# Fine levels of a linear attention on their diagonal blocks, and a new order of copies and differences in a differential attention

## What was changed

In the differential attention ScalarE now copies the four transposed tiles and VectorE the two later ones, one unit behind. VectorE's difference is cut in two: the scalar factors come first, then the copy of the unit before and the maximum of part 2u+3, and only then the difference itself. TensorE's order is as it was.

In the linear attention level 0 and levels 3 to 7, whose blocks all lie within 32 tokens, are computed as 32 x 32 blocks on the diagonal, into two banks each, gathered with narrow masks in a tile `diag`, and put into attnT at the end, two blocks by ScalarE and two by VectorE. Level 7 uses the keys without decay. The states' share is spread over the last two levels on TensorE. Levels 1 and 2 are as they were.

```diff
@@ -1113,11 +1117,11 @@
             act.activation(prob[u % 2][:, comp, :], flat[:, o:o + NALL], ACT.Exp, bias=neg_max[u % 2][:, comp:comp + 1],
                            accum_out=diff_total[:, u, comp:comp + 1]).then_inc(S("diff_exp"), 1)
 
-        def later_tiles(u):
-            b = full(act, ("tB", u))
+        def first_tiles(u):
+            b = full(act, ("tA", u))
             if u >= 2:
                 full(act, ("pv", u - 2))
-            act.activation(probT[u % 2][:, 4:NTA, :], ps[:, b, 0:2 * P].rearrange("p (t q) -> p t q", t=2), ACT.Copy).then_inc(S("probT_b"), 1)
+            act.activation(probT[u % 2][:, 0:4, :], ps[:, b, :].rearrange("p (t q) -> p t q", t=4), ACT.Copy).then_inc(S("probT_a"), 1)
 
         def outputs(u):
             h, qt = pairs[u]
...
@@ -1133,10 +1137,10 @@
         exps(0, 1)
         last = len(pairs) - 1
         for u in range(len(pairs)):
+            if u:
+                first_tiles(u - 1)
             if u < last:
                 exps(u + 1, 0)
-            if u:
-                later_tiles(u - 1)
             if u >= 2:
                 outputs(u - 2)
             if u < last:
...
@@ -1151,7 +1155,7 @@
             if u == 4:
                 meanwhile()
         act.activation(root_first[:, :], c("eps"), ACT.Sqrt)
-        later_tiles(last)
+        first_tiles(last)
         outputs(last - 1)
         outputs(last)
 
...
@@ -1197,13 +1201,16 @@
             dve.tensor_reduce(neg_max[u % 2][:, comp:comp + 1], flat[:, r * 1024:r * 1024 + NALL], AX, ALU.max, negate=True)\
                .then_inc(S("neg_max"), 1)
 
-        def difference(u):
+        def factors(u):
             dve.wait_ge(S("diff_exp"), 2 * u + 2)
-            i, p = inv[u % 2], prob[u % 2]
+            i = inv[u % 2]
             mark("diff_step", dve.reciprocal(i[:, 0:1], diff_total[:, u, 1:2]))
             settle(dve, "diff_step")
             mark("diff_step", dve.scalar_tensor_tensor(out=i[:, 1:2], in0=diff_total[:, u, 0:1], scalar=lam[:, 4:5], in1=i[:, 0:1],
                                                        op0=ALU.mult, op1=ALU.mult))
+
+        def difference(u):
+            i, p = inv[u % 2], prob[u % 2]
             settle(dve, "diff_step")
             dve.scalar_tensor_tensor(out=p[:, 0, :], in0=p[:, 1, :], scalar=i[:, 1:2], in1=p[:, 0, :], op0=ALU.mult, op1=ALU.add)\
                .then_inc(S("prob_ready"), 1)
...
@@ -1213,16 +1220,22 @@
         values_vector(dve, *chunks_a[-1][:2])
         context_keys(dve, HEADS - 1)
         maximum(2)
+        def later_tiles(u):
+            if u >= 2:
+                full(dve, ("pv", u - 2))
+            b = full(dve, ("tB", u))
+            dve.tensor_copy(probT[u % 2][:, 4:NTA, :], ps[:, b, 0:2 * P].rearrange("p (t q) -> p t q", t=2)).then_inc(S("probT_b"), 1)
+
         for u in range(len(pairs)):
-            difference(u)
+            factors(u)
+            if u:
+                later_tiles(u - 1)
             if u + 1 < len(pairs):
                 maximum(2 * u + 3)
-            if u >= 2:
-                full(dve, ("pv", u - 2))
-            b = full(dve, ("tA", u))
-            dve.tensor_copy(probT[u % 2][:, 0:4, :], ps[:, b, :].rearrange("p (t q) -> p t q", t=4)).then_inc(S("probT_a"), 1)
+            difference(u)
             if u + 2 < len(pairs):
                 maximum(2 * u + 4)
+        later_tiles(len(pairs) - 1)
         mark("diff_step", dve.scalar_tensor_tensor(out=diff_eps[:, :], in0=diff_total[:, :, 0], scalar=EPS, in1=diff_total[:, :, 0],
                                                    op0=ALU.mult, op1=ALU.mult))
         for i in range(2):
...
@@ -1277,10 +1290,29 @@
 
         return t.rearrange("p (n two s) -> p n two s", two=2, s=s)
 
-    def gla_level(pe, li, banks=range(4)):
-
-        q, k = (lq[li % 2], lk[li % 2]) if li else (gqx[:, :, :].rearrange("p c n -> p (c n)"), gkx[:, :, :].rearrange("p c n -> p (c n)"))
-        for b in banks:
+    fine_bank = {0: 0, 3: 4, 4: 6, 5: 4, 6: 6, 7: 4}
+
+    def level_done(li):
+        return ("level", li, 1 if li in fine_bank else 3)
+
+    def gla_level(pe, li):
+
+        q = lq[li % 2] if li else gqx[:, :, :].rearrange("p c n -> p (c n)")
+        k = lk[li % 2] if 0 < li < len(LEVELS) else gkx[:, :, :].rearrange("p c n -> p (c n)")
+        if li in fine_bank:
+            for half in range(2):
+                claim(pe, fine_bank[li] + half, ("level", li, half))
+            for u in range(2 * NT):
+                for half in range(2):
+                    rows = slice(64 * half, 64 * half + 64)
+                    for o in range(0, P, 32):
+                        at = (u % 2) * N + (u // 2) * P + o
+                        mm = pe.matmul(ps[o:o + 32, fine_bank[li] + half, u * 32:u * 32 + 32], k[rows, at:at + 32], q[rows, at:at + 32],
+                                       start=True, stop=True)
+                    if u == 2 * NT - 1:
+                        mm.then_inc(bank_full(fine_bank[li] + half), 1)
+            return
+        for b in range(4):
             at_bank = b + 4 * (li % 2)
             claim(pe, at_bank, ("level", li, b))
             rows = slice(64 * (b % 2), 64 * (b % 2) + 64)
...
@@ -1358,16 +1390,17 @@
             mm.then_inc(bank_full(4 + pair), 1)
 
         for li in range(1, len(LEVELS) + 1):
-            if li == len(LEVELS):
+            if li == len(LEVELS) - 1:
                 pe.wait_ge(S("qe_ready"), 2)
                 read(pe, ("u", len(directions) - 1, 4))
                 from_states(0)
+            if li == len(LEVELS):
+                from_states(1)
             pe.wait_ge(S("lq_ready"), li)
-            pe.wait_ge(S("lk_ready"), li)
+            if li < len(LEVELS):
+                pe.wait_ge(S("lk_ready"), li)
             gla_level(pe, li)
-        from_states(1)
-        for b in range(4):
-            read(pe, ("level", len(LEVELS), b))
+        pe.wait_ge(S("diag_ready"), 4)
         within(0)
         within(1)
         within(2)
...
@@ -1408,6 +1441,10 @@
                .then_inc(bank_empty(b), 1)
 
         def level_decay(li):
+            if li == len(LEVELS):
+                act.wait_ge(S("level_sums"), 4 * (li - 1) + 2)
+                act.activation(lq[li % 2][:, :], lq[li % 2][:, :], ACT.Exp, scale=GATE_SCALE).then_inc(S("lq_decay"), 1)
+                return
             for sums, t, done in ((2, lk[li % 2], "lk_decay"), (4, lq[li % 2], "lq_decay")):
                 act.wait_ge(S("level_sums"), 4 * (li - 1) + sums)
                 act.activation(t[:, :], t[:, :], ACT.Exp, scale=GATE_SCALE).then_inc(S(done), 1)
...
@@ -1449,6 +1485,11 @@
 
         split_slots(act, firsts["mix1"] + 1)
 
+        read(act, ("level", len(LEVELS), 0))
+        read(act, ("level", len(LEVELS), 1))
+        for o in (0, 32):
+            act.activation(attnT[o:o + 32, :, :, o:o + 32], diag[o:o + 32, :, :, :], ACT.Copy).then_inc(S("diag_ready"), 1)
+
         def output_high(h):
             act.wait_ge(S("og_t"), h + 1)
             act.activation(hh[:, h, :], t1[h % 2][:, 0:N], ACT.Copy).then_inc(S("og_hi"), 1)
...
@@ -1503,13 +1544,14 @@
         q = gqx[:, :, :].rearrange("p c n -> p (c n)")
 
         def attention(li):
-            mask = ca("levels", li * P, (li + 1) * P).unsqueeze(1).unsqueeze(1).broadcast_to([P, 2, 2, P])
-            for b in range(4):
+            at = 32 * (li - COARSE if li else 0)
+            mask = ca("fine", at, at + 32).unsqueeze(1).unsqueeze(1).broadcast_to([P, NT, 2, 32])
+            for half in range(2):
                 if li:
-                    read(dve, ("level", li - 1, b))
-                at_bank = full(dve, ("level", li, b))
-                got = ps[:, at_bank, :].rearrange("p (t h i) -> p t h i", t=2, h=2)
-                to = attnT[:, 2 * (b // 2):2 * (b // 2) + 2, b % 2::2, :]
+                    read(dve, ("level", li - 1 if li > COARSE + 1 else 0, half))
+                at_bank = full(dve, ("level", li, half))
+                got = ps[:, at_bank, 0:2 * NT * 32].rearrange("p (t c i) -> p t c i", t=NT, c=2)
+                to = diag[:, :, half::2, :]
                 if li == 0:
                     ins = dve.tensor_tensor(to, got, mask, ALU.mult)
                 else:
...
@@ -1520,14 +1562,15 @@
 
             s = LEVELS[li - 1]
             if li >= 3:
-                full(dve, ("level", li - 2, 3))
+                full(dve, level_done(li - 2))
             fw, bw = halves(cumx[:, 0, :], s), halves(cumx[:, 1, :], s)
             to_q, to_k = halves(lq[li % 2][:, :], s), halves(lk[li % 2][:, :], s)
             shape = [P, 2 * N // (2 * s), s]
             mid_f = fw[:, :, 0, s - 1:s].broadcast_to(shape)
             mid_b = bw[:, :, 1, 0:1].broadcast_to(shape)
-            mark("level_sums", dve.tensor_tensor(to_k[:, :, 0, :], mid_f, fw[:, :, 0, :], ALU.subtract))
-            mark("level_sums", dve.tensor_tensor(to_k[:, :, 1, :], mid_b, bw[:, :, 1, :], ALU.subtract))
+            if s > 1:
```

(21 more changed lines are left out.)

## The computation

```python
def diff_attend(q, k_all, v_all, lam):
    def one_block(qb):                       # 128 queries
        s = jnp.einsum('bhqcd,bhkcd->bhcqk', qb, k_all).astype(jnp.float32) * (DIFF_DH ** -0.5)
        p = jax.nn.softmax(s, axis=-1)
        a = (p[:, :, 0] - lam.astype(jnp.float32) * p[:, :, 1]).astype(v_all.dtype)
        return jnp.einsum('bhqk,bhkd->bhqd', a, v_all)

def gla_chunk_scan(q, k, v, g, s0):
    def step(state, inp):
        qc, kc, vc, gc = inp
        cum = jnp.cumsum(gc, axis=2)
        o_inter = jnp.einsum('bhcd,bhde->bhce', qc * jnp.exp(cum), state)
        rel = cum[:, :, :, None, :] - cum[:, :, None, :, :]
        decay = jnp.exp(jnp.where(mask[:, :, None], rel, -jnp.inf))
        attn = jnp.einsum('bhid,bhjd,bhijd->bhij', qc, kc, decay)
        o = o_inter + jnp.einsum('bhij,bhje->bhie', attn, vc)
        ...

def gla_bidir(q, k, v, g_f, g_b, s0_f, s0_b):   # the sum of a forward and a backward scan
```

## The kernel as it stood

| what | value |
|---|---|
| median of 3 runs | 2075.94 us (2074.49 to 2076.79) |
| the profiled execution's own time | 2078.38 us |
| its span | 2076.4 us |
| TensorE busy with matmuls | 1976.8 us (95%) |
| VectorE, ScalarE, GpSimd busy | 929.1, 745.2 and 706.1 us |
| chain that ended last, by engine | PE 86%, DVE 7%, ACT 3%, issue 2% |
| line 441 (the weight streams) in that chain | 75% |

### One profiled run, no edit

The page is one execution under the profiler, slowest core; times in us unless marked ns, Lnnn a source line. Parts: engine busy times, 40 slices in busy tenths (PEclk is TensorE's granted clock), DMA queues, the critical chain, the costliest instruction groups (busy, mean ns, idle before and its releaser), DMA issues.

```text
span 2076.4 us, 25531 instructions
## 1 busy us (share of the span) xinstructions
PE 1976.8 (95%) x9954; PEld 1561.8 (75%) x9954; DVE 929.1 (45%) x1358; ACT 745.2 (36%) x1235; POOL 706.1 (34%) x296
## 2 busy tenths in 40 slices
PE   7999988799999999999999989889999999999998
PEld 5787857687888888788888867656876768888886
DVE  2642586844444420444443334676776522332102
ACT  4533364533322311432322134546255432323222
POOL 1421110423444444344444433220421343444442
PEclk9999998879999999999999999999999999999999
DMA  7751110013444442334445422200210222232231
GB/s 309 299 210 41 42 62 1 21 41 104 150 146 147 161 173 91 112 132 146 147 149 194 173 77 82 71 32 21 92 62 31 82 81 82 100 94 98 92 100 61
DMA packets 60125, 223.60 MB, mean 108 GB/s; under 512 B 6800, under 2 KB 7056, under 8 KB 58256
## 3 DMA queue, kind: packets, MB, share of 16 engines
q1 hardware_dynamic: 59472, 220.13, 30.7%
q10 hardware_dynamic: 576, 2.43, 0.3%
HBM read 220.43 MB, written 2.10 MB: 107 GB/s over the span
## 4 chain that ended last, share of the span: by engine, by line
PE 86%; DVE 7%; ACT 3%; issue 2%; DMA 1%; SPq 0%; POOL 0%; DVEq 0%; ACTq 0%
PE ps L441 75%; DVE neg_max L1197 1%; PE ps L587 1%; DMA mod_w<-mod_w 1%; PE ps L2231 1%; ACT w_hi L454 1%; PE ps L1052 1%; PE ps L2402 1%; PE ps L2423 0%; PE ps L1071 0%; PE ps L2253 0%; PE ps L974 0%; PE ps L2411 0%; DVE ps L693 0%; DMA raw<-stream 0%
## 5 line engine op out<-in xcount | busy, mean ns | idle before, releaser
L1820 POOL TENSOR_TENSOR w_lo<-raw,w_hi 128x1024 fp32r<-128x1024 f32 x276 | 668.1, 2421 | 1295.9 <-ACT w_hi L454 696.0
L441 PE MATMUL ps<-hh,w_hi 128*128 128x512 f32 (+1 forms) x1512 | 605.3, 400 | 21.2 <-DVE hl L679 8.8
L441 PE MATMUL ps<-hl,w_hi 128*128 128x512 f32 (+1 forms) x1512 | 595.9, 394 | 0.0
L441 PE MATMUL ps<-hh,w_lo 128*128 128x512 f32 (+1 forms) x1512 | 595.2, 394 | 0.0
L441 PEld LDWEIGHTS ps<-hh,w_hi 128*128 128x128 f32 (+1 forms) x1512 | 287.7, 190 | 94.7 <-issue 30.3
L441 PEld LDWEIGHTS ps<-hh,w_lo 128*128 128x128 f32 (+1 forms) x1512 | 287.5, 190 | 62.4
L441 PEld LDWEIGHTS ps<-hl,w_hi 128*128 128x128 f32 (+1 forms) x1512 | 288.0, 190 | 58.1
L1793 ACT ACTIVATE w_hi<-raw 128x1024 fp32r<-128x1024 f32 x126 | 133.8, 1062 | 478.0 <-PE ps L441 478.0
L507 DVE SCALAR_TENSOR_TENSOR mod_raw<-mod_raw,cond_ada 128x1024 f32<-128x1024 f32 x72 | 118.1, 1642 | 245.6 <-DMA mod_raw<-late 245.6
L441 PE MATMUL ps<-act_hi,w_hi 128*128 (+1 forms) x528 | 208.8, 396 | 0.0
L441 PE MATMUL ps<-act_lo,w_hi 128*128 (+1 forms) x528 | 208.8, 396 | 0.0
(11 more groups left out here) (432 smaller groups left out, 2340.7 us busy)
## 6 DMA issues: line engine op xcount, KB each, us to landing
raw<-stream SPq DMA_DIRECT2D x284, 512.0 KB, 3.3
mod_raw<-late SPq DMA_DIRECT2D x72, 512.0 KB, 4.4
early_raw<-early SPq DMA_DIRECT2D x32, 512.0 KB, 6.4
mod_w<-mod_w SPq DMA_DIRECT2D x8, 1024.0 KB, 20.1
xT<-xT SPq DMA_DIRECT2D x2, 1024.0 KB, 6.3
xT<-xT ACTq DMA_DIRECT2D x2, 1024.0 KB, 6.3
out<-fin SPq DMA_DIRECT2D x8, 256.0 KB, 2.2
csta<-csta SPq DMA_DIRECT2D x1, 1344.0 KB, 5.7
```

What stands on the lines that cost most here:

```text
L441: mm = pe.matmul(out, w, r, start=first and i == 0, stop=last and i == 2)
L1820: pool.tensor_tensor(lo[:, :], raw[n % RING][:, :], hi[:, :].bitcast(F32), ALU.subtract)\
```

## Measured

New time over old: 1.0141, so slower.

The changed kernel takes 2106.48 us (median of 4 runs, 2102.77 to 2107.94) against 2075.72 us before: a ratio of 1.0141, 95% interval 1.0128 to 1.0155, 30.8 us slower. The profiled execution's span is 2105.5 us.

What follows compares the result with a forecast made beforehand. The prediction took a loop in the differential attention, closing within one unit at 5.66 us instead of 3.84, to bound its period. Its terms: 2075.94 + 22 + 5 - 7 = 2096 us, range 2084 to 2120.

Steps and rivals of the forecast that it cites:

- The circle: Differential attention: difference, transposes, scores, maximum and next difference wait on each other within one unit, 5.66 us; plus 22 us.
- The clock: Differential attention: some units may pay more because TensorE's granted clock falls after a thin stretch; plus 5 us.
- The swap of the copies: Differential attention: VectorE copies two tiles instead of four, which takes some 0.3 us from it.
- The compact levels: Linear attention: masked copies at a quarter of the elements take 0.7 us instead of 2.58 a level; minus 7 us.
- ScalarE's path: Linear attention: subtractions and ScalarE's exponential take over as limit, leaving 1 us of 1.9 gained per level.

Runs made afterwards that it cites:

- the compact levels alone: The changed kernel with the differential attention as before the change, keeping only the 32 x 32 blocks in the linear attention: 2067.26 us, ratio 0.9957.

## Review

### Why the prediction was right, and one term too small

The prediction was 2096 us with a range of 2084 to 2120, 90% for slower; 2106.48 us were measured, against 2075.72 before. Main cause: VectorE's difference of a unit was put behind the maximum of the next unit's second scores, and TensorE issues those scores only behind work that needs the difference of the unit before. This closed a dependence within one unit. The period went from 3.84 to 5.68 us, and to 7.3 us where TensorE, idle for 1.97 us in the unit, ran part of it at a granted clock of 0.50. With this order alone the kernel before took 37.5 us more; with the order put back in the changed kernel the time fell from 30.8 us above the kernel before to 5.2 us above it.

- **The circle and its period were right.** The prediction added the pieces of the path (2.12 us from the first transposes to the scores, 1.56 for these, 0.96 for the maximum, 1.02 for the difference) to 5.66 us; 5.68 were measured at the full clock. It counted 22 us for that. From the first difference to the fifteenth passed 58.35 us before (268.47 to 326.82); fourteen periods of 5.68 are 79.5 us, so 21 us more. In a variant in which the clock stayed at 1.00 (next point) they took 82.02 us, 24 us more.
- **The clock was the term that was sized wrong.** The prediction added 5 us. In the changed kernel the same stretch took 96.48 us (268.08 to 364.56), 17 us above fourteen periods of 5.68. Eight of the last eleven of these periods took 7.3 us at a mean granted clock of 0.77, together 13 us. With eight more transposes a unit, whose result is written over, TensorE's gap fell from 1.97 to 0.95 us, the clock stayed at 1.00, the stretch took 82.02 us, and the kernel was 13 to 16 us faster. So 14.5 of the 17 us came with the lower clock, and 2.5 with other waits of the early units. The right sign came from one slice before the change (TensorE busy 2.05 us of 4, then a granted clock of 0.67 in the next 4 us). The size would have been nearer had the prediction asked what a unit costs at the lower level: transposes, values and scores are about 3.7 us of TensorE in a unit and nearly all of them are in the circle, so what they lose at the lower clock is paid in full (1.6 us in a long unit). In the Trainium skill, page "TensorE: Matmul & The Clock Gate", Part 1 (The HAM clock gate), the clock has just two levels, 1.2 GHz after idleness and 2.4 GHz when busy. The trace agrees: in slices of 1 us the granted clock of a long unit is 0.50 in the middle and 1.00 at its end, so 0.77 is a mean over both levels, and the values take 2.77 us there and 1.50 in a short unit.
- **The swap of the copies was named as a small gain, and it is a loss.** The prediction took some 0.3 us a unit off VectorE for it, gave it no term of its own in the sum, and did not follow ScalarE's order. In the changed kernel VectorE was not the bound. With the order put back the period was 4.54 us and not 3.8: by the chain, ScalarE's copy of the four tiles stands behind the exponential, and TensorE's last transposes, and with them the next scores, wait for it. That kernel is 15.1 us slower than the one with the compact levels alone. Only 5 us of this are the steady units. The other 11 us lie in the first seven periods, where ScalarE has other work that now stands ahead of that copy: TensorE waits up to 2.8 us for it, and in one of these periods, of 7.78 us, the granted clock is 0.56. In the changed kernel most of this is hidden, since only the longest circle counts: the order alone costs 37.5 us, order and swap together 30.8 + 9.9 = 40.7 us, a difference of 3 us that is not clear of the noise.
- **The compact levels gain, 9.9 us instead of 7, but not where they were expected to.** The prediction took 1 us from each of four levels, as if ScalarE's path were the next limit. From VectorE's multiplication of level 5 to that of level 6 passed 5.98 us before and 5.80 us after, so only 0.2 us were gained. The masked copies lost 1.8 us, but GpSimd's multiplication, which the prediction left out, still began 2.4 us after VectorE's of the level before had ended, and took 2.4 us. VectorE's now started while GpSimd's was running (448.53 beside 447.38 to 449.74) and took 2.28 us, where it took 1.24 behind it. The gain is elsewhere. Level 0 takes TensorE 1.5 us and not 5.0, and from its start to the next weight stream pass 6.7 us and not 10.7. From level 4 to level 5 pass 6.3 us instead of 7.6. The last multiplication starts 4.6 us after the one before it instead of 6.0, and from its start to the products with attnT pass 7.7 us instead of 11.4.
- **The terms close.** By the two traces the fourteen periods took 38.1 us more, the fifteenth 1.6 more (at a mean granted clock of 0.67), and the linear attention with the work between its levels 10.2 less; the start of the first difference is 0.4 us earlier. Together that is 29.1 us, and so is the difference of the two profiled spans (2105.5 and 2076.4 us). The profiled executions themselves took 2107.31 and 2078.38 us, 28.9 apart; the 2 us up to the 30.8 of the medians are the spread between executions.

What is not settled is how the steady units would run with the order put back and the copy placed elsewhere in ScalarE's order; no kernel tried it. That the copy's place behind ScalarE's other work makes up the 15.1 us was read from the traces and not tested alone.

### What to carry to other kernels

Before an instruction is moved behind another on a busy engine, follow what the other one waits for through every engine's order, back to the moved one: if it comes back within one turn of the loop, the period is the sum of that path and no longer the busiest engine's time. When such a path adds idle time on TensorE, price its work at both clock levels. Before a copy is moved to another engine, look in that engine's order for what will stand ahead of it, in the early turns too. Work taken from one engine can put that engine's next instruction beside one of another engine that holds it up, as happened to the multiplication here.

### What the runs showed of the hardware that was not expected

VectorE's multiplication of 128 x 1024 from two tiles in SBUF took 1.22 to 1.24 us when GpSimd was between instructions and 2.27 to 2.80 us when GpSimd's own multiplication was already running; it then ended 1.08 to 1.09 us after GpSimd's. Where VectorE's started first, by 0.05 us (418.88 in the changed kernel), it took 1.22 us and GpSimd's 3.41 instead of 2.35. In the Trainium skill, page "SBUF — State Buffer", section "Who interferes with whom", a VectorE instruction with two SBUF inputs contends with a GpSimd instruction that reads SBUF; the trace agrees.

The two copies of 32 x 512 from `diag` took VectorE 3.90 us beside GpSimd's split of the weights (455.65 to 460.48), and ScalarE 1.28 us for the two of the same size. The products waited for VectorE's. In the four kernels that have these copies they took 2.91 to 3.90 us, the longer the earlier they started against the split, and ended 0.29 or 0.30 us after it each time. The same page of the Trainium skill, in the same section, counts copies among the operations that can take the port pair both engines share. That fits, but no run here had these copies without GpSimd's work.

128 matmul records with 64 x 32 weights and 32 columns took 1.29 to 1.55 us a level, against 3.8 to 5.1 us for the 32 records of full tiles of 64 x 128 that they replaced. At a granted clock of 0.50 it was 1.55 against 5.13 us; at 1.00 the small ones took 1.29 and 1.41 us, and full tiles of another level 2.82.
